# A decoder block in float32: the second feed-forward block starts on its first token half while the mixer's last six row tiles are made

## The chip, the cores and the metric

The kernel runs on one core of a Trainium2 chip. The time is the device time of one execution in microseconds (us); lower is better. Five engines work side by side, each through its own list of instructions in order: TensorE (PE) multiplies, VectorE (DVE) and ScalarE (ACT) work elementwise, GpSimd (POOL) does the rotary arithmetic and starts some transfers, SyncE (SP) starts most transfers. They wait for one another through semaphores that the program names.

## The reference

One layer on x of 1024 tokens by 1024 features, with three gated residual steps and a final modulated norm:

```python
h = modulate(rmsnorm(x, g_ffn1), sh1, sc1); x = x + 0.5 * gt1 * swiglu(h, w1, w3, w2)      # first feed-forward block
h = modulate(rmsnorm(x, g_mix),  sh2, sc2); x = x + gt2 * hybrid_mixer(h, ...)             # attention heads | short convolution
h = modulate(rmsnorm(x, g_ffn2), sh3, sc3); x = x + 0.5 * gt3 * swiglu(h, w1', w3', w2')   # second feed-forward block
out = modulate(rmsnorm(x, g_final), shf, scf)
```

`swiglu` is (silu(h w1) * (h w3)) w2 with 2816 hidden features. The mixer projects h, runs four heads of causal differential attention (two softmax maps each) over blocks of 128 queries, runs a gated convolution on the other half of the width, and multiplies both by one output projection `w_out`.

## The kernel before, in words

x is held transposed in `X`: two token halves of 512, each as eight chunks of 128 features by 512 tokens. A float32 operand is held as a high part (a rounded copy, made by ACT) and a low part (the remainder, made by DVE by subtracting), and each product is three matmuls: high by high, high by low, low by high. The mixer's weights come as 32 units of 128 x 1024 (`units`), loaded by SP into a ring of three (`Mr`) and split into `Mh` and `Ml`; the last two, `U_WO2` and the one behind it, are the rows of `w_out` for heads 2 and 3.

A head of attention is eight steps (`body`, L839 on ACT, L1341 on DVE, L1729 on PE). In step i, DVE makes the weighted difference of the two softmax maps (`difference`, L1326: into one buffer, so it waits until PE has turned the previous one) and the row maxima of the next step (L1310, L1312); ACT makes the next exponentials, copies turned blocks from PSUM (`DT`, L866) and squares an output block (L821); PE makes scores, turns the difference (L1795) and multiplies by the values. PE fills its gaps with projections of the next head and with row tiles (`out_job`) of the previous head's output projection; the last head has no next head, so it has only the row tiles of unit `U_WO2`, eleven in the steps and five behind them.

Behind the last head come the 16 row tiles of the last unit, eight for each token half. DVE adds each to `X` (`add_out`, L1211), ACT squares it (`square`, L689), DVE sums the squares (L1180). When a half is complete PE makes the mean (`mean`), ACT the root (L693), DVE the reciprocal spread over a tile (L1187, L1189), and PE broadcasts it (`bcast`). Then the second feed-forward block begins: ACT and DVE split its first eight weight tiles from `Raw` into `Wh` and `Wl` (`prep_hi` L553, `prep_lo` L919). DVE scales each chunk of `X` by the broadcast (`nm`, L1004), ACT applies shift and scale twice, into the high part and back into `X` (`b_chunk`, L605), and DVE makes the low part (`b_chunk_lo`, L1010).

`plain_group` multiplies those eight tiles by the chunks, first token half 0 (banks 0 to 3), then half 1 (banks 4 to 7), chunk by chunk, 12 matmuls each. Everything behind it uses sums and differences of quarters of the operand (`t_add` L1020, `t_hi` L614, `t_lo` L1026) and is made pass by pass, numbered t = 8, 9, 10 and on; DVE and ACT make its operands in a fixed order behind the 16 chunks: the gate products of the first group (`plain_silu` L575, `plain_mul` L962), four quarter sums, and weight tiles between them. Pass 10 also waits until ACT has copied the result of pass 8 out of PSUM (L588), and that copy stands behind weight tiles 11 to 14 on ACT.

The order on each engine is the order in which this code is written; no planner is used.

Of the kernel before, what the change touches and what calls it, by code (L numbers as in the profile page):

```python
# [5 lines left out]
F32 = mybir.dt.float32  # L6
F32R = mybir.dt.float32r
ALU = mybir.AluOpType
# [133 lines left out]
def program(nc, up_w, down_w, units, ada, x_t, cols_d, lam_d, rope_d, square_d, out_t):  # L142
    ctx = ExitStack()
    with ctx:
# [130 lines left out]

        def raw_of(u, j):

            return Raw[:, 2 * (u % 2) + j // 2, j % 2, :]

# [78 lines left out]
        def _(sp):  # L358
            def load_up(ph, u):
                for f in range(GF):  # L360
                    n = 2 * (u % 2) + f
                    if u >= 4:
                        sp.wait_ge(w_lo, N_FFN * ph + at_up(u - 2, 6) + 1)
                    elif u >= 2:
                        sp.wait_ge(w_lo, N_FFN * ph + 5 + u)
                    elif ph:
                        sp.wait_ge(pv_done, HEADS * QB)
                    sp.dma_start(flat(Raw[:, n, :, :]), up_w[ph, u, f]).then_inc(up_loaded[n], 16)

# [162 lines left out]
        def _(act):  # L532
            def prep_hi(ph, o):

                slot = o % SLOTS
                if o < 8:
# [3 lines left out]
                    act.wait_ge(up_loaded[2 * u + f], 16 * (NG * ph + 1))  # L540
                    src = raw_of(u, 2 * f + kh)
                else:
# [73 lines left out]
            def up(ph):  # L616
                for c in range(NH * KT):
                    b_chunk(ph, c)
# [53 lines left out]
            def split_hi(n, wait, value):  # L672

                act.wait_ge(wait, value)
                act.wait_ge(raw_loaded[n % RING], 16 * (n // RING + 1))
                nc.scalar.activation(Mh[:, n % RING, :], Mr[:, n % RING, :], ACT.Copy).then_inc(hi_done, 1)

# [155 lines left out]
            def body(hh, nq, ny, prev, nxt):  # L833
# [3 lines left out]
                for i in range(QB):  # L837
# [36 lines left out]
                    if rotated:  # L874
                        exchange(j, 0, TmpA[:, 1, :])
                    if rotated and j % 2:
                        split_hi(nq + 3 + j // 2, job_done, J + j + 1)
                if prev and nxt and ny + 3 < UNITS:
                    split_hi(ny + 3, job_done, J + 20)

# [21 lines left out]
            up(1)  # L902
# [4 lines left out]
        def _(dve):  # L907
            def prep_lo(ph, o):

                slot = o % SLOTS  # L910
                if o < 8:
                    src = raw_of(o % 2, 2 * (o % 4 // 2) + o // 4)
# [116 lines left out]
            def up(ph):  # L1029
                if ph:  # L1030
                    nm(ph, 0)
                    nm(ph, 1)
                for c in range(NH * KT):
                    if ph and c + 2 < NH * KT:
# [96 lines left out]
            def split_lo(n):  # L1131

                dve.wait_ge(hi_done, n + 1)
                nc.vector.tensor_tensor(Ml[:, n % RING, :], Mr[:, n % RING, :], Mh[:, n % RING, :].bitcast(F32),
                                        ALU.subtract).then_inc(lo_done, 1)

# [204 lines left out]
            def body(hh, nq, ny, prev, nxt):  # L1341
# [4 lines left out]
                for i in range(QB):  # L1346
# [9 lines left out]
                    if nxt and i - 1 in steps and steps.index(i - 1) % 2:  # L1356
                        split_lo(nq + 3 + steps.index(i - 1) // 2)
# [7 lines left out]
                if prev and nxt and ny + 3 < UNITS:  # L1365
                    split_lo(ny + 3)

# [11 lines left out]
            for h in range(NH):  # L1379
                o_lo(h, 4 + h, GDONE["att"] + (HEADS - 1) * NH)  # L1380
            for t in range(NH * KT):
                add_out(JOBS["end"] - 16, 1, t, t % BANKS)
# [5 lines left out]
                if t == KT + 5:  # L1388
                    spread(4)
            for o in range(4):  # L1390
                prep_lo(1, o)
            spread(5)
            for o in range(4, 8):
                prep_lo(1, o)
            up(1)
# [4 lines left out]
        def _(pe):  # L1400
# [15 lines left out]
            def plain_group(ph):  # L1416

                for h in range(NH):
                    for k in range(KT):
                        pe.wait_ge(b_lo, 24 * ph + KT * h + k + 1)  # L1420
                        which, kk = operand(h, k)
                        for j in range(4):
# [12 lines left out]
                            elif h == 1 and k == KH - 1 and j == 3:  # L1435
                                made.then_inc(half_used, 1)

            def plain_free(ph, h, j):

                if h == 0:  # L1440
                    if ph and j == 0:
                        pe.wait_ge(evac, EVAC["end"])
                    elif ph == 0 and j == 0:
                        pe.wait_ge(row_done, 1)
                elif j == 0:
                    if ph == 0:
                        pe.wait_ge(mod_done, 2)
# [115 lines left out]
            def out_job(bank, ns, t):  # L1563

                h, d = t // KT, t % KT
                for f, n in enumerate(ns):
                    s, w = n % RING, blk(d)
                    mm(PS[:, bank, :], Mh[:, s, w], Gh[:, f, half(h)], f == 0, False)
                    mm(PS[:, bank, :], Mh[:, s, w], Gl[:, f, half(h)], False, False)
                    made = mm(PS[:, bank, :], Ml[:, s, w], Gh[:, f, half(h)], False, f == len(ns) - 1)  # L1570
                made.then_inc(job_done, 1)

            def mean(q):
# [240 lines left out]
            pe.wait_ge(lo_done, U_WO2 + 2)  # L1814
            for t in range(NH * KT):
                if t % KT == 0:
                    pe.wait_ge(g_ready, GDONE["end"] - NH + t // KT + 1)
                if t == 4:
                    pe.wait_ge(g_ready, GDONE["end"])
                if t >= BANKS:  # L1820
                    pe.wait_ge(evac, EVAC["end"] - 16 + t - BANKS + 1)
                out_job(t % BANKS, (U_WO2 + 1,), t)
                if t == KT + 3:
                    mean(4)
                if t == KT + 7:
                    bcast(4)
            mean(5)
            bcast(5)
            up(1)
# [82 lines left out]
```

## Time and profile before

| | us |
|---|---|
| median of 3 runs (lowest, highest) | 1990.77 (1989.86, 1991.44) |
| the profiled execution, its own time | 1988.9 |
| its span, first to last instruction | 1987.1 |
| PE busy in the span | 1850.6 (93%) |
| DVE busy | 1286.5 (65%) |
| ACT busy | 782.1 (39%) |

The granted clock of TensorE has a mean of 0.967 of full speed over the span. The page's chain of waits, followed back from the last instruction, lies on PE for 82% of the span and on DVE for 8%. So the time is PE's work and the places where PE waits; how long PE waits at one place is read in that place, and what ended the wait stands in brackets behind a row of the timeline.

### The profile page before, as it was taken

How to read it: one execution, taken by the hardware profiler on the slowest of the kernel's cores; microseconds unless marked ns; L12 is line 12 of the kernel's file. 1: busy time of each engine (PE TensorE's matmuls, PEld its weight loads, DVE VectorE, ACT ScalarE, POOL GpSimd, SP SyncE). 2: the span in 40 equal slices, each digit the busy share in tenths (PEclk: the TensorE clock that was granted, in tenths of full speed). 3: DMA queues.
4: the chain of work that ended last, by engine and by line, in shares of the span. 5: the costliest groups of instructions: out<-in, count | busy, mean ns of one | idle time of the engine just before them, and what ended most of it. 6: DMA issues, size and time to landing. Idle time of an engine off the chain costs nothing.

```text
span 1987.1 us, 22946 instructions
## 1 busy us (share of the span) xinstructions
PE 1850.6 (93%) x8248; PEld 1479.4 (74%) x8248; DVE 1286.5 (65%) x1978; ACT 782.1 (39%) x1401; POOL 260.1 (13%) x400
## 2 busy tenths in 40 slices
PE   3699999999999997999998998789999999999996
PEld 0578888888788885878876675567888888878885
DVE  2787777777576775444325767787766666657676
ACT  2543333333344554211125545474333333334445
POOL 1012111121110000000303330001211111121000
PEclk8799999999999998999999998989999999999998
DMA  7136565565675421101211100223545454387432
GB/s 302 43 117 217 203 213 199 204 216 210 205 235 148 117 71 47 64 32 54 64 43 43 43 21 2 92 89 133 196 175 177 167 188 168 135 273 213 133 94 85
DMA packets 100496, 269.76 MB, mean 136 GB/s; under 512 B 13088, under 2 KB 13472, under 8 KB 100256
## 3 DMA queue, kind: packets, MB, share of 16 engines
q1 hardware_dynamic: 60976, 144.20, 21.1%
q0 software_dynamic: 33728, 115.37, 17.3%
q10 hardware_dynamic: 5680, 8.73, 1.5%
q8 instruction: 66, 1.08, 0.2%
q14 instruction: 46, 0.38, 0.1%
HBM read 209.53 MB, written 54.53 MB: 133 GB/s over the span
## 4 chain that ended last, share of the span: by engine, by line
PE 82%; DVE 8%; ACT 3%; DMA 2%; issue 2%; ACTq 1%; POOL 1%; DVEq 0%; POOLq 0%
PE PS L1406 58%; PE PS L1402 22%; DMA X<-x_t 1%; DVE X L1211 1%; DVE NMax L1312 1%; ACTq L787 1%; PE PS L1795 1%; DMA TmpA<-TmpA 1%; DVE X L1090 1%; DVE SqSum L1180 0%; ACTq L716 0%; DVE Wl L919 0%; POOL TmpA L510 0%; ACT TmpG L708 0%; DVE AdaSum L1157 0%
## 5 line engine op out<-in xcount | busy, mean ns | idle before, releaser
L1406 PE MATMUL PS<-Bh,Wh 128*128 128x512 f32 x1120 | 442.7, 395 | 5.5 <-ACT T L588 5.5
L1406 PE MATMUL PS<-Bl,Wh 128*128 128x512 f32 x1120 | 442.0, 395 | 0.0
L1406 PE MATMUL PS<-Bh,Wl 128*128 128x512 f32 x1120 | 441.3, 394 | 0.0
L1406 PEld LDWEIGHTS PS<-Bh,Wh 128*128 128x128 f32 x1120 | 210.6, 188 | 57.5 <-DVE Wl L919 6.3
L1406 PEld LDWEIGHTS PS<-Bh,Wl 128*128 128x128 f32 x1120 | 210.5, 188 | 50.3
L1406 PEld LDWEIGHTS PS<-Bl,Wh 128*128 128x128 f32 x1120 | 210.7, 188 | 49.1
L1406 PE MATMUL PS<-Wh 128*128 128x512 f32 x616 | 240.3, 390 | 1.6 <-DVE T L985 1.6
L1406 PE MATMUL PS<-Wh,Wl 128*128 128x512 f32 x616 | 239.7, 389 | 0.0
L1406 PE MATMUL PS<-Wl,Wh 128*128 128x512 f32 x616 | 239.7, 389 | 0.0
L951 DVE TENSOR_TENSOR Wl<-RawB,Wh 128x512 fp32r<-128x512 f32 x154 | 106.5, 692 | 136.3 <-ACT Wh L563 135.1
L563 ACT ACTIVATE Wh<-RawB 128x512 fp32r<-128x512 f32 x154 | 97.3, 632 | 235.0 <-PE PS L1406 235.0
L588 ACT ACTIVATE T<-PS 128x512 f32<-128x512 f32 x120 | 71.7, 598 | 266.6 <-PE PS L1406 266.6
L919 DVE TENSOR_TENSOR Wl<-Sums,Wh 128x512 fp32r<-128x512 f32 x160 | 110.2, 689 | 90.9 <-ACT Wh L553 90.8
L1402 PE MATMUL PS<-Hh,Mh 128*128 128x512 f32 x320 | 131.9, 412 | 4.1 <-DVE Hl L1204 3.0
L1406 PEld LDWEIGHTS PS<-Wh 128*128 128x128 f32 x616 | 115.7, 188 | 26.1 <-DVE T L985 2.5
L919 DVE TENSOR_TENSOR Wl<-Raw,Wh 128x512 fp32r<-128x512 f32 x136 | 92.4, 688 | 65.0 <-ACT Wh L553 64.7
L1406 PEld LDWEIGHTS PS<-Wh,Wl 128*128 128x128 f32 x616 | 115.6, 188 | 24.0
L1406 PEld LDWEIGHTS PS<-Wl,Wh 128*128 128x128 f32 x616 | 115.7, 188 | 24.0
L553 ACT ACTIVATE Wh<-Sums 128x512 fp32r<-128x512 f32 x160 | 98.2, 623 | 78.5 <-DVE Sums L937 54.0
L1402 PE MATMUL PS<-Hl,Mh 128*128 128x512 f32 x320 | 128.1, 400 | 0.0
L1402 PE MATMUL PS<-Hh,Ml 128*128 128x512 f32 x320 | 127.7, 399 | 0.0
L975 DVE TENSOR_TENSOR T<-T,PS 128x512 f32<-128x512 f32 x120 | 82.2, 685 | 45.6 <-PE PS L1406 42.7
(169 smaller groups left out, 2918.6 us busy)
## 6 DMA issues: line engine op xcount, KB each, us to landing
Raw<-up_w SPq DMA_DIRECT2D x88, 512.0 KB, 5.7
Ada<-ada POOLq DMA_DIRECT2D x72, 512.0 KB, 4.0
g_dram<-T SPq DMA_DIRECT2D x88, 256.0 KB, 2.4
W2s<-down_w POOLq DMA_DIRECT2D x88, 256.0 KB, 4.7
s_dram<-W2s POOLq DMA_DIRECT2D x88, 256.0 KB, 2.5
GQ<-g_dram POOLq DMA_DIRECT2D x88, 256.0 KB, 3.5
RawB<-s_dram SPq DMA_DIRECT2D x88, 256.0 KB, 2.9
RawB<-down_w SPq DMA_DIRECT2D x66, 256.0 KB, 2.7
```

The lines of the kernel that those rows point to most:

```text
L553: nc.scalar.activation(Wh[:, slot, :], src, ACT.Copy).then_inc(w_hi, 1)
L563: nc.scalar.activation(Wh[:, 4 + m % 4, :], RawB[:, m % 8, :], ACT.Copy).then_inc(w_hi, 1)
L588: nc.scalar.activation(T[:, 4 * w + q, :], PS[:, x + (j == 1), :], ACT.Copy).then_inc(acopy, 1)
L787: act.dma_start(to[a:a + 32, :], TmpA[a ^ 32:(a ^ 32) + 32, slot, :]).then_inc(shifted[j % 2], 16)
L919: nc.vector.tensor_tensor(Wl[:, slot, :], src, Wh[:, slot, :].bitcast(F32), ALU.subtract).then_inc(w_lo, 1)
L951: nc.vector.tensor_tensor(Wl[:, 4 + m % 4, :], RawB[:, m % 8, :], Wh[:, 4 + m % 4, :].bitcast(F32), ALU.subtract).then_inc(w_lo, 1)
L975: nc.vector.tensor_tensor(T[:, 4 * w + q, :], T[:, 4 * w + q, :], PS[:, x + (j != 4), :], ALU.add)\
L1090: nc.vector.scalar_tensor_tensor(X[:, h, k, :], PS[:, (Y_BANKS if i % 2 else X_BANKS)[d], :], Gate[:, 2 * ph, k:k + 1], X[:, h, k, :], ALU ...
L1211: nc.vector.scalar_tensor_tensor(X[:, h, d, :], PS[:, bank, :], Gate[:, n, d:d + 1], X[:, h, d, :], ALU.mult, ALU.add).then_inc(evac, 1)
L1312: nc.vector.tensor_reduce(NMax[:, c:c + 1], scores(c, 0, i + 1), AX.X, ALU.max, negate=True)\
L1402: return nc.tensor.matmul(out, lhs, rhs, start=first, stop=last)
L1406: return nc.tensor.matmul(out, lhs, rhs, start=first, stop=last, skip_group_check=True)
```

## The change

Four things change together.

1. The first loads of the second block's weights (2 x 2 transfers) go to a new buffer `First`, and SP starts them when the last projection of the last head is made, not when all attention is done.
2. The eight splits into `Wh` and `Wl` move from behind the last row tiles into the last head: one `prep_hi` at the end of each of the eight steps on ACT, one `prep_lo` at the end of each step on DVE, which waits for it.
3. The last weight unit is split into `Gh[:, 1]` and `Gl[:, 1]` instead of the ring, at the end of the head before the last, since the ring's place is overwritten by the second block's operand while the last row tiles still read the unit.
4. PE makes 10 of the last 16 row tiles, then the mean and broadcast of half 0, then begins `plain_group`: ahead of each of its first six chunks stands one of the six row tiles left (banks 4 and 5 in turn). The mean of half 1 stands ahead of chunk 7 and its broadcast behind it. ACT and DVE follow: in the loop over the eight chunks of half 0 stand the six squares, additions and sums, and DVE's `spread(5)` stands between the low parts of chunks 6 and 7. The chunks of half 1 follow.

```diff
+        First, _ = place("First", [P, 4, 2, HALF], like=h0_at + 8 * K)
...
+        def unit_place(n):
+            if n == UNITS - 1:
+                return Gh[:, 1, :], Gl[:, 1, :]
+            return Mh[:, n % RING, :], Ml[:, n % RING, :]
+
+        def out_bank(t):
+            return t % BANKS if t < KT else 4 + t % 2
...
-                    elif u >= 2:
-                        sp.wait_ge(w_lo, N_FFN * ph + 5 + u)
+                    elif ph and u < 2:
+                        sp.wait_ge(job_done, LAST_PROJECTION)
...
+                    to = First if ph and u < 2 else Raw
+                    sp.dma_start(flat(to[:, n, :, :]), up_w[ph, u, f]).then_inc(up_loaded[n], 16)
...
             def up(ph):
-                for c in range(NH * KT):
+                for c in range(KT * ph, NH * KT):
                     b_chunk(ph, c)
...
+                    if not nxt:
+                        prep_hi(1, i)
+                if prev and nxt:
+                    if ny + 3 < UNITS:
+                        split_hi(ny + 3, job_done, J + 20)
+                    else:
+                        split_hi(UNITS - 1, k_moved, HEADS - 1)
...
-            for t in range(NH * KT):
+            def out_square(t):
                 act.wait_ge(evac, EVAC["end"] - NH * KT + t + 1)
                 square(4 + t // KT, t % KT)
-                if t == KT + 3:
+
+            for t in range(KT + 2):
+                out_square(t)
+                if t == KT:
                     root(4)
-            for o in range(4):
-                prep_hi(1, o)
+            for c in range(KT):
+                b_chunk(1, c)
+                if c < 6:
+                    out_square(KT + 2 + c)
             root(5)
-            for o in range(4, 8):
-                prep_hi(1, o)
...
+                    if not nxt:
+                        prep_lo(1, i)
+                if prev and nxt:
+                    split_lo(min(ny + 3, UNITS - 1))
...
+            for t in range(KT + 2):
+                last_out(t)
+            spread(4)
+            nm(1, 0)
+            nm(1, 1)
+            for c in range(KT):
+                b_chunk_lo(1, c)
+                if c < 6:
+                    last_out(KT + 2 + c)
+                    nm(1, c + 2)
+                elif c == 6:
+                    spread(5)
...
             def plain_group(ph):
                 for h in range(NH):
                     for k in range(KT):
+                        if ph and h == 0 and k < 6:
+                            last_out(KT + 2 + k)
+                        if ph and h == 0 and k == KT - 1:
+                            mean(5)
                         pe.wait_ge(b_lo, 24 * ph + KT * h + k + 1)
...
+                    if ph and h == 0:
+                        bcast(5)
...
+            for t in range(KT + 2):
+                last_out(t)
+            mean(4)
+            bcast(4)
             up(1)
```

What the order of instructions becomes at three places. First ACT in steps 4 and 5 of the last head (`PR` exponentials, `O` output block, `DT` turned blocks, `Junk` the square; two lines of `DT` are two turns by PE). Before:

```order
L809 ACTIVATE PR,Sum<-PS,NMax 128x768 x2
L815 ACTIVATE O<-PS,RSum 128x128
L866 ACTIVATE DT<-PS 128x512
L866 ACTIVATE DT<-PS 128x128
L821 ACTIVATE Junk,SqO<-O 128x128
L809 ACTIVATE PR,Sum<-PS,NMax 128x896 x2
```

Now:

```order
L825 ACTIVATE PR,Sum<-PS,NMax 128x768 x2
L831 ACTIVATE O<-PS,RSum 128x128
L882 ACTIVATE DT<-PS 128x512
L882 ACTIVATE DT<-PS 128x128
L837 ACTIVATE Junk,SqO<-O 128x128
L569 ACTIVATE Wh<-First 128x512
L825 ACTIVATE PR,Sum<-PS,NMax 128x896 x2
```

The high part of a weight tile stands behind the copies of the turned blocks and the square. On DVE in steps 5 and 6 of that head, now (`X` are the row tiles' additions, the last line the next difference):

```order
L1336 TENSOR_REDUCE NMax<-PS 128x1
L1235 SCALAR_TENSOR_TENSOR X<-PS,Gate,X 128x512 x3
L943 TENSOR_TENSOR Wl<-First,Wh 128x512
L1343 RECIPROCAL RSum<-Sum 128x2
L1345 SCALAR_TENSOR_TENSOR Ratio<-RSum,LamS,Sum 128x1
L1350 SCALAR_TENSOR_TENSOR PR<-PR,Ratio 128x896
```

The line with `First` is new: the low part, which needs ACT's high part, stands ahead of the reciprocal, the ratio and the difference of the next step. Last, DVE where half 0 ends, now (`Bl` low parts of chunks 5, 6, 7 of half 0 and then, as `BlB`, chunk 0 of half 1; `X<-X,PS` the scaling `nm`; `Spread` belongs to half 1):

```order
L1034 TENSOR_TENSOR Bl_59<-X,Bh_58 128x512
L1235 SCALAR_TENSOR_TENSOR X<-PS,Gate,X 128x512
L1204 TENSOR_TENSOR SqSum<-SqSum,Sq 128x512 x2
L1028 TENSOR_TENSOR X<-X,PS 128x512
L1034 TENSOR_TENSOR Bl_59<-X,Bh_58 128x512
L1211 RECIPROCAL Inv<-Root 128x4
L1213 COPY Spread<-Inv 128x512
L1034 TENSOR_TENSOR Bl_59<-X,Bh_58 128x512
L1028 TENSOR_TENSOR X<-X,PS 128x512 x3
L1034 TENSOR_TENSOR BlB_65<-X,BhB_64 128x512
```

Before, the last addition, sum and spread all stood ahead of the first scaling, and the 16 chunks followed without a break; now they stand among the chunks, with the scaling of half 1 behind its own spread.

## Rows read from the trace of the kernel before

**Rows 1.** Stretches: length, then busy PE, PEld, DVE, ACT, POOL; clock; DMA share; GB/s.
```profile
1218.00:1270.00 52.00, 40.19 (x196) 28.65 (x195) 33.62 (x65) 26.66 (x69) 0.00 (x0) 0.84 0.00 1
1277.57:1307.12 29.55, 19.11 (x80) 15.34 (x80) 28.38 (x48) 16.97 (x30) 0.00 (x0) 0.77 0.47 174
1330.08:1361.16 31.08, 29.07 (x126) 23.23 (x124) 27.15 (x30) 14.17 (x18) 3.22 (x6) 1.00 0.26 86
1361.88:1987.10 625.22, 607.25 (x2660) 495.14 (x2660) 420.85 (x643) 243.19 (x421) 80.62 (x150) 0.98 0.49 166
```

**Rows 2.** Timeline of PE: start, us, instruction, [idle before <- what ended it].
```profile
1288.54 1.05 PE L1402 MATMUL PS<-Mean,SqSum 128*128 128x1 f32 x8 [2.46 <-DVE SqSum L1180]
...
1295.57 1.16 PE L1402 MATMUL PS<-Square,Spread 128*128 128x128 f32 x8 [1.52 <-DVE Spread L1189]
...
1301.84 2.07 PE L1402 MATMUL PS<-Square,Spread 128*128 128x128 f32 x8 [1.09 <-DVE Spread L1189]
...
1307.12 0.79 PE L1402 MATMUL PS<-Bh,Wh 128*128 128x512 f32 x1 [3.21 <-DVE Bl L1010]
...
1331.28 0.39 PE L1402 MATMUL PS<-BhB,Wh 128*128 128x512 f32 x1
...
1361.88 0.66 PE L1406 MATMUL PS<-Bh,Wh 128*128 128x512 f32 x1 [2.74 <-ACT T L588]
```

**Rows 3.** Timeline of ACT, last head: end of the squares of steps 4, 5, 6.
```profile
1247.07 0.19 ACT L821 ACTIVATION_READ_ACCUMULATOR Junk<-O 128x1 f32 x1
...
1254.97 0.19 ACT L821 ACTIVATION_READ_ACCUMULATOR Junk<-O 128x1 f32 x1
...
1262.63 0.19 ACT L821 ACTIVATION_READ_ACCUMULATOR Junk<-O 128x1 f32 x1
```

**Rows 4.** Timeline of DVE, last head: differences, and maxima that waited for scores.
```profile
1240.77 0.15 DVE L1319 RECIPROCAL RSum<-Sum 128x2 f32<-128x2 f32 x1
...
1241.22 0.89 DVE L1326 SCALAR_TENSOR_TENSOR PR<-PR,Ratio 128x640 f32<-128x640 f32 x1
...
1246.76 1.02 DVE L1326 SCALAR_TENSOR_TENSOR PR<-PR,Ratio 128x768 f32<-128x768 f32 x1 [0.62 <-PE PS L1795]
...
1248.39 0.30 DVE L1310 TENSOR_TENSOR PS<-PS,Square 128x128 f32<-128x128 f32 x1 [0.61 <-PE PS L1402]
...
1254.56 1.15 DVE L1326 SCALAR_TENSOR_TENSOR PR<-PR,Ratio 128x896 f32<-128x896 f32 x1 [0.56 <-PE PS L1795]
...
1256.40 0.30 DVE L1310 TENSOR_TENSOR PS<-PS,Square 128x128 f32<-128x128 f32 x1 [0.69 <-PE PS L1402]
...
1262.12 1.28 DVE L1326 SCALAR_TENSOR_TENSOR PR<-PR,Ratio 128x1024 f32<-128x1024 f32 x1 [1.00 <-PE PS L1795]
```

**Rows 5.** Timeline of PE, last head: the turn of the last difference.
```profile
1265.38 1.06 PE L1795 MATMUL PS<-Square,PR 128*128 128x128 f32 x4
```

**Rows 6.** Timeline of ACT: eight weight splits' first four, squares, chunks, gate, copy.
```profile
1291.89 0.63 ACT L689 ACTIVATE Sq<-X 128x512 f32<-128x512 f32 x1 [0.76 <-DVE X L1211]
...
1298.01 2.17 ACT L553 ACTIVATE Wh<-Raw 128x512 fp32r<-128x512 f32 x4
...
1304.82 0.81 ACT L605 ACTIVATE Bh<-X,Mod,Scale 128x512 fp32r<-128x512 f32 x1 [1.69 <-DVE X L1004]
...
1327.54 1.28 ACT L575 ACT_TABLE_LOAD   x1
...
1329.38 0.60 ACT L575 ACTIVATE T<-PS 128x512 f32<-128x512 f32 x1 [0.56 <-PE PS L1402]
...
1361.16 0.57 ACT L588 ACTIVATE T<-PS 128x512 f32<-128x512 f32 x1
```

**Rows 7.** Timeline of DVE: an addition, four weight splits, the first gate product.
```profile
1291.11 0.75 DVE L1211 SCALAR_TENSOR_TENSOR X<-PS,Gate,X 128x512 f32<-128x512 f32 x1
...
1298.75 2.49 DVE L919 TENSOR_TENSOR Wl<-Raw,Wh 128x512 fp32r<-128x512 f32 x4
...
1330.08 0.69 DVE L962 TENSOR_TENSOR T<-T,PS 128x512 f32<-128x512 f32 x1 [1.83 <-PE PS L1402]
```

More of the change, by code:

```diff
@@ L274, in operand, with raw_of @@
             return ((0, 5), ("B12", 3))[h][k // KH], k % KH
[L276 to L278 removed]
+        def raw_of(u, j, ring=Raw):
+            return ring[:, 2 * (u % 2) + j // 2, j % 2, :]
+        def unit_place(n):
[4 more added lines that the diff above has]
+            return t % BANKS if t < KT else 4 + t % 2
         def source(u, j):
@@ L540, in prep_hi @@
                     act.wait_ge(up_loaded[2 * u + f], 16 * (NG * ph + 1))
-                    src = raw_of(u, 2 * f + kh)
+                    src = raw_of(u, 2 * f + kh, First if ph else Raw)
                 else:
@@ L911, in prep_lo @@
                 if o < 8:
-                    src = raw_of(o % 2, 2 * (o % 4 // 2) + o // 4)
+                    src = raw_of(o % 2, 2 * (o % 4 // 2) + o // 4, First if ph else Raw)
                 else:
@@ L1030, in up @@
                 if ph:
-                    nm(ph, 0)
-                    nm(ph, 1)
-                for c in range(NH * KT):
+                    nm(ph, KT)
+                    nm(ph, KT + 1)
+                for c in range(KT * ph, NH * KT):
                     if ph and c + 2 < NH * KT:
@@ L1133, in split_lo @@
                 dve.wait_ge(hi_done, n + 1)
-                nc.vector.tensor_tensor(Ml[:, n % RING, :], Mr[:, n % RING, :], Mh[:, n % RING, :].bitcast(F32),
-                                        ALU.subtract).then_inc(lo_done, 1)
+                high, low = unit_place(n)
+                nc.vector.tensor_tensor(low, Mr[:, n % RING, :], high.bitcast(F32), ALU.subtract).then_inc(lo_done, 1)
             def g_lo(slot, h, count):
@@ L1355, in body @@
                             o_lo(h, (4 if nxt else 6) + h, GDONE["att"] + hh * NH - NH)
-                    if nxt and i - 1 in steps and steps.index(i - 1) % 2:
+                    if nxt and i - 1 in steps and steps.index(i - 1) % 2 and nq + 3 + steps.index(i - 1) // 2 < UNITS - 1:
                         split_lo(nq + 3 + steps.index(i - 1) // 2)
@@ L1380, in _, with last_out @@
                 o_lo(h, 4 + h, GDONE["att"] + (HEADS - 1) * NH)
-            for t in range(NH * KT):
-                add_out(JOBS["end"] - 16, 1, t, t % BANKS)
+            def last_out(t):
+                add_out(JOBS["end"] - 16, 1, t, out_bank(t))
                 q, d = 4 + t // KT, t % KT
@@ L1441, in plain_free @@
                     if ph and j == 0:
-                        pe.wait_ge(evac, EVAC["end"])
+                        pe.wait_ge(evac, EVAC["end"] - KT)
                     elif ph == 0 and j == 0:
@@ L1445, in plain_free @@
                 elif j == 0:
-                    if ph == 0:
+                    if ph:
+                        pe.wait_ge(evac, EVAC["end"])
+                    else:
                         pe.wait_ge(mod_done, 2)
@@ L1566, in out_job, with last_out @@
                 for f, n in enumerate(ns):
[L1567 to L1570, printed above, removed]
+                    high, low = (a[:, blk(d)] for a in unit_place(n))
+                    mm(PS[:, bank, :], high, Gh[:, f, half(h)], f == 0, False)
+                    mm(PS[:, bank, :], high, Gl[:, f, half(h)], False, False)
+                    made = mm(PS[:, bank, :], low, Gh[:, f, half(h)], False, f == len(ns) - 1)
                 made.then_inc(job_done, 1)
+            def last_out(t):
+                if t % KT == 0:
+                    pe.wait_ge(g_ready, GDONE["end"] - NH + t // KT + 1)
+                if t == 4:
+                    pe.wait_ge(g_ready, GDONE["end"])
+                if t >= BANKS:
+                    freed = t - BANKS if t < KT else (4 + t % 2 if t < KT + 2 else t - 2)
+                    pe.wait_ge(evac, EVAC["end"] - NH * KT + freed + 1)
+                out_job(out_bank(t), (U_WO2 + 1,), t)
             def mean(q):
@@ L1814, in _ @@
             pe.wait_ge(lo_done, U_WO2 + 2)
[L1815 to L1828, printed above, removed]
+            for t in range(KT + 2):
+                last_out(t)
+            mean(4)
+            bcast(4)
             up(1)
```

18 lines of the change are left out of this document (4 added, 14 removed).

## The prediction

> **What bounds the kernel now.** I read the busy times by stretch first, then the PE timeline between the last head and the second feed-forward block, then ACT and DVE over the same time. Over the last 625 us PE is busy for 607 [rows 1]: whatever is late when pass 10 starts arrives at the end almost whole, as at most 18 us of idle time are left to take it back. In the stretch that the change is aimed at, from the first of the last 16 row tiles (1277.57) to the first matmul of the second block (1307.12), PE is busy 19.1 of 29.6 us, in waits of 2.46, 1.52, 1.09 and 3.21 us among others [rows 1, 2]. But DVE is busy for 28.4 of them [rows 1]: the waits of PE there are DVE's work, and the change moves DVE's work about without taking any away. Before that lies the last head: PE busy 40 of 52 us, DVE 34, ACT 27 [rows 1]. It looks as if it had room, but each step is a chain through all three engines, and there the order counts, not the busy share. Behind it lies the place where PE waits next: pass 10 waits 2.74 us for ACT's copy [rows 2], which ends a run of 31.1 us from the first gate product, in which DVE is busy 27.2 [rows 1, 6, 7].
>
> **Part 1, the splits in the last head.** DVE's low part needs ACT's high part, and ACT makes that behind the copies of the turned difference and the square. So the difference of step i+1 now waits for the end of ACT's step i, where before it started as soon as PE had turned the difference of step i. Price of one step: from the end of the square, 0.63 for the high part (four take 2.17, and a square of that shape alone takes 0.63) [rows 6], 0.69 for the low part (four take 2.49) [rows 7], 0.45 for reciprocal and ratio, from 1240.77 to 1241.22 [rows 4], 1.77 in all. The squares of steps 4, 5 and 6 end at 1247.26, 1255.16 and 1262.82 [rows 3]. So the differences of steps 5, 6 and 7 would start at 1249.03, 1256.93 and 1264.59, and they started at 1246.76, 1254.56 and 1262.12 [rows 4]: 2.27, 2.37 and 2.47 late. These add up from step to step, since a late difference makes late maxima, exponentials, copies and square. What a step takes back is a wait that vanishes: the maxima behind the differences of steps 5 and 6 waited 0.61 and 0.69 for scores [rows 4]. That leaves 1.66 + 1.68 + 2.47 = 5.8. The differences of steps 3 and 4 stand in the same order; I count 1.7 each, 3.4. Those of steps 1 and 2 I count as hidden by the root and the turned output of the head before. At the end, the last turn starts at 1265.38 [rows 5], 1.98 after the last difference ended (1262.12 + 1.28): that slack goes too. 5.8 + 3.4 - 2.0 = **+7.2 us**. From both sides: 0, if all of it vanished in waits; 7 x 2.47 = 17.3, if nothing did. No gain is possible, as nothing leaves this head. The edits beside it I cost at nothing: the loads of `First` start a head earlier than before, and in the last head, where they are first read, the DMA engines have nothing else (share 0.00 [rows 1]), and on SP only the stores of x, far later, are queued behind their wait. The last unit's split moves by part of a head, and DVE's half of it (twice the width of a weight tile, at most 2 x 0.69 [rows 7]) stands ahead of the next head's first difference, whose step waits for the root in any case.
>
> **Part 2, from the first of the 16 row tiles (call it 0) to pass 10.** Before, that is 1361.88 - 1277.57 = 84.3 us [rows 2]. Now:
> - The mean of half 0 comes at 11.0 as before, because DVE's additions and sums of eight tiles set it [rows 2]. Mean 1.05; the root is now not behind squares of half 1, so the spread comes 1.09 later as it did for half 1; broadcast 1.16 [rows 2]: 14.3. From a broadcast's end to the first matmul (1303.91 to 1307.12) it takes 3.21 [rows 2]: **17.5**, where before it was 29.6. That is the gain the change is after, 12 us.
> - Six chunks with a row tile each. PE needs 15 matmuls x 0.228 (607.25 / 2660) [rows 1] = 3.42. DVE and ACT go round in a ring: low part 0.69, addition 0.75 [rows 7], square 0.63, two activations (1327.54 - 1304.82) / 16 = 1.42 [rows 6], together 3.49, as the square of tile c must be done before ACT takes chunk c+1. With handovers 3.6: 21.6, so 39.1.
> - Chunk 6 (12 matmuls, 2.74), the mean of half 1 (1.05), its spread (1.09), and then the low part of chunk 7 (0.69), which is queued on DVE behind that spread: PE waits. Chunk 7 2.74, broadcast 1.16: 48.6. Then again 3.21 with nothing for PE to do: half 1 begins at **51.8**, where before it began at 53.7 (1331.28) [rows 2]. Of 12 us, 2 are left.
> - But the chunks of half 1 can't be scaled before 48.6. ACT starts 0.91 after a broadcast (1303.91 to 1304.82) and needs 8 x 1.42: its table load for the gate comes at 60.9, where it came at 50.0 (1327.54) [rows 6]. DVE and ACT are 11 us late with everything that pass 8 and on need.
> - From the table load to the first gate product 2.54, less the 0.56 that ACT waited for PE, which is now long done [rows 6, 7]: 62.9. From there to ACT's copy 31.1 us passed, in which DVE had 27.2 of work [rows 1]; its other waits were for PE, and vanish. So the copy comes at 90.1 and pass 10, 0.72 later, at **90.8**: 90.8 - 84.3 = **+6.5 us**. Bounds: -2.4, if only PE counted there (51.8, 96 matmuls, passes 8 and 9, and the old wait of 2.74: 81.9); +10.4, if DVE's waits stayed.
>
> **The clock.** In the stretch from 1277.57 the granted clock is 0.77 of 2.4 GHz, so part of it ran at 1.2 GHz, with PE waiting between small matmuls; the same broadcast took 1.16 and then 2.07 [rows 1, 2]. The new waits round chunk 7 may do the same: 0.9 for the broadcast and, at double, 2.7 for the chunk, 0 to 3.7. I take the middle, **+1.9**.
>
> **The sum.** 7.2 + 6.5 + 1.9 = +15.6 us. The profiled execution took 1988.9 us (1987.1 in the span), so 2004.5 for one like it; the median of the runs is 1.9 above it, and to the median I predict 1990.8 + 15.6 = **2006.4 us**.
>
> **Rivals.**
> 1. The last head has room for the splits. For it: DVE is idle for 18 and ACT for 25 of its 52 us [rows 1]. Against it: the rows of three steps, where the difference started right at the end of a turn. Then +6.5 + 1.9: 1999.2.
> 2. PE sets the pace, as the change intends: the spread and the second broadcast hide, DVE's lateness is taken up by its waits. Half 1 would begin at 17.5 + 6 x 3.42 + 2 x 2.74 + 1.05 + 1.16 = 45.7, 8.0 earlier: with nothing lost in the head 1982.8. Against it: DVE has 28.4 us of work in 29.6 already. Something between this and rival 1 would be no change.
> 3. The lower clock spreads into the last head. There the granted clock is 0.84 already [rows 1], and PE would wait some 2 us more in each step. Two turns and a row tile stand in a step's chain; the last turn took 1.06 for four blocks [rows 5], and if that was the lower level it is 0.5 at the upper. About 1 us more in each of five steps, and the full 3.7 behind: 2006.4 + 5 + 1.8 = 2013.2. The Trainium skill, "TensorE: Matmul & The Clock Gate", section "What's actually happening", says that the throttled rate is the default and activity releases it: by that rule rival 3 is what longer waits bring, and the trace agrees in so far as the clock is below full in both stretches where PE waits.
>
> **How the numbers follow.** My case, +11 to +19 (2002 to 2010): 0.58. Rival 1 (1996 to 2002): 0.17. Rival 3 (2010 to 2016): 0.16. Rival 2: 0.05. No change, within 0.2% or 4 us, which is about what a measurement of this kernel can tell: 0.04. So faster 0.05, same 0.04, slower 0.91. The range leaves out rival 2, no change, and the outer ends of rivals 1 and 3: 1998 to 2014.
>
> **What would show it.** In the changed kernel's trace: DVE's low parts from `First` in steps 3 to 6 wait for ACT, and the differences of steps 5 to 7 follow one another at about 9 us instead of 7.7; the last head is 7 us longer. From the first of the 16 row tiles, the second block's first matmul comes at about 17.5, half 1 at about 52, with waits of PE of some 1.8 ahead of chunk 7 and 3.2 behind the broadcast; ACT's gate table load comes at 61; and PE waits some 11 us at pass 10, on ACT's copy, where it waited 2.74. I am wrong if the differences keep their distance, or if pass 10 waits no longer than before.

## The result, and the profile after

The changed kernel takes 2007.47 us in the median (2006.74 to 2011.03, 4 runs), the kernel before took 1991.11 beside it (1989.86 to 1991.75). The ratio is 1.0087, 95% interval 1.0069 to 1.0104: slower by 16.4 us, where 15.6 were forecast, inside the range of 1998 to 2014. The profiled execution is the slowest of the four: 2011.03 us, 2009.2 in the span, 22.1 over the span of before.

The busy times by stretch of the changed kernel, same columns as [rows 1]: the end of the last head from the last turn on, from the first of the 16 row tiles to the second block's first matmul, from the first gate product to ACT's copy, and from pass 10 to the end.

```profile
1273.34:1288.34 15.00, 11.87 (x48) 8.85 (x48) 6.50 (x10) 5.99 (x13) 0.00 (x0) 0.71 0.00 0
1288.34:1308.62 20.28, 14.30 (x50) 10.84 (x50) 14.31 (x24) 7.98 (x13) 0.00 (x0) 0.68 0.35 130
1356.32:1383.37 27.05, 23.71 (x101) 18.82 (x99) 26.79 (x30) 13.74 (x18) 3.22 (x6) 0.98 0.31 114
1384.09:2009.20 625.11, 607.19 (x2660) 495.02 (x2660) 420.66 (x643) 243.15 (x421) 80.63 (x150) 0.98 0.50 166
```

From pass 10 to the end it is 625.11 us, before it was 625.22 [rows 1]. So everything was lost ahead of pass 10, and nothing came back behind it. The first matmul of the block does come sooner behind the first row tile, 20.28 instead of 29.55 us, and from the first gate product on DVE has no more idle time: 26.79 of 27.05 us.

DVE in steps 5 to 7 of the last head, timeline of the changed kernel, for [rows 4]. Its low part of a weight split (L943) now stands ahead of each difference (L1350):

```profile
1251.97 0.69 DVE L943 TENSOR_TENSOR Wl<-First,Wh 128x512 fp32r<-128x512 f32 x1 [1.99 <-ACT Wh L569]
...
1253.03 1.02 DVE L1350 SCALAR_TENSOR_TENSOR PR<-PR,Ratio 128x768 f32<-128x768 f32 x1
...
1261.30 0.69 DVE L943 TENSOR_TENSOR Wl<-First,Wh 128x512 fp32r<-128x512 f32 x1 [2.03 <-ACT Wh L569]
...
1262.35 1.15 DVE L1350 SCALAR_TENSOR_TENSOR PR<-PR,Ratio 128x896 f32<-128x896 f32 x1
...
1270.74 0.69 DVE L943 TENSOR_TENSOR Wl<-First,Wh 128x512 fp32r<-128x512 f32 x1 [2.99 <-ACT Wh L569]
...
1271.99 1.29 DVE L1350 SCALAR_TENSOR_TENSOR PR<-PR,Ratio 128x1024 f32<-128x1024 f32 x1 [0.23 <-DVE Ratio L1345]
```

The differences are 9.32 and 9.64 us apart, where they were 7.80 and 7.56. The waits for PE behind which they stood before are gone; in their place DVE waits 2 to 3 us for ACT's high part. PE's turns, for which these differences waited in [rows 4], now end well ahead of them:

```profile
1250.49 0.33 PE L1848 MATMUL PS<-Square,PR 128*128 128x128 f32 x1 [3.23 <-ACT DT L882]
...
1259.60 0.44 PE L1848 MATMUL PS<-Square,PR 128*128 128x128 f32 x2 [0.69 <-ACT DT L882]
...
1268.48 0.90 PE L1848 MATMUL PS<-Square,PR 128*128 128x128 f32 x3 [3.15 <-ACT DT L882]
```

They end at 1250.82, 1260.04 and 1269.38, so the buffer stood free for 2.2, 2.3 and 2.6 us before the next difference started.

PE from the last turn to pass 10, timeline of the changed kernel, for [rows 2] and [rows 5]:

```profile
1273.34 1.12 PE L1848 MATMUL PS<-Square,PR 128*128 128x128 f32 x4
...
1303.48 2.08 PE L1435 MATMUL PS<-Square,Spread 128*128 128x128 f32 x8 [1.02 <-DVE Spread L1213]
...
1308.62 0.80 PE L1435 MATMUL PS<-Bh,Wh 128*128 128x512 f32 x1 [1.78 <-DVE Bl L1034]
...
1317.89 0.51 PE L1435 MATMUL PS<-Bh,Wh 128*128 128x512 f32 x1 [0.16 <-DVE Bl L1034]
...
1332.73 0.50 PE L1435 MATMUL PS<-Bh,Wh 128*128 128x512 f32 x1 [0.83 <-DVE Bl L1034]
...
1338.21 0.50 PE L1435 MATMUL PS<-Bh,Wh 128*128 128x512 f32 x1 [1.63 <-DVE Bl L1034]
...
1341.11 1.05 PE L1435 MATMUL PS<-Square,Spread 128*128 128x128 f32 x8
...
1345.22 0.50 PE L1435 MATMUL PS<-BhB,Wh 128*128 128x512 f32 x1 [3.06 <-DVE BlB L1034]
...
1351.47 0.79 PE L1435 MATMUL PS<-BhB,Wh 128*128 128x512 f32 x1 [3.88 <-DVE X L1028]
...
1384.09 0.47 PE L1439 MATMUL PS<-Bh,Wh 128*128 128x512 f32 x1 [4.06 <-ACT T L604]
```

These are the last turn, the broadcast of half 0, chunks 0, 2, 6 and 7 of half 0, the second broadcast (of half 1), the start of half 1, a wait inside its first chunk, and pass 10. ACT in the same stretch, for [rows 6]: the table load for the gate and the copy that pass 10 waits for.

```profile
1354.34 1.28 ACT L591 ACT_TABLE_LOAD   x1
...
1383.37 0.57 ACT L604 ACTIVATE T<-PS 128x512 f32<-128x512 f32 x1
```

Pass 10 starts 22.2 us later than before. In this one execution they divide so: 0.6 were there ahead of the last head (two differences of DVE, 1210.70 against 1210.07); 9.2 more came up to the last difference; 1.9 went back, as the last turn now starts 0.06 behind the end of that difference, not 1.98; 2.8 between the last turn and the first row tile (15.00 against 12.19); 11.4 between the first row tile and pass 10 (95.75 against 84.31). The 2.8, and some 2 of the 11.4, are the lower clock of this execution (below; D, in the same order up to half 1, has 93.8 in place of the 95.8); the medians don't have all of it.

### The profile page after: what moved, and what is told of

The parts are those of the page before. It is cut to its first block, busy times and chain, and to the rows that moved or that the text cites. A ratio compares the mean times of both kernels' runs of the same rounds, so it can differ in the third digit from the quotient of the medians.

```text
span 2009.2 us, 22947 instructions
## 1 busy us (share of the span) xinstructions
PE 1862.9 (93%) x8248; PEld 1484.6 (74%) x8248; DVE 1285.8 (64%) x1978; ACT 781.6 (39%) x1401; POOL 259.6 (13%) x400
## 4 chain that ended last, share of the span: by engine, by line
PE 79%; DVE 9%; ACT 5%; issue 2%; DMA 2%; ACTq 1%; POOL 1%; DVEq 0%; POOLq 0%
PE PS L1439 58%; PE PS L1435 21%; DMA X<-x_t 1%; DVE NMax L1336 1%; DVE X L1235 1%; PE PS L1848 1%; DMA TmpA<-TmpA 1%; ACTq L803 1%; DVE X L1044 1%; DVE PR L1350 1%; DVE X L1114 1%; DVE Wl L943 1%; ACT X L621 0%; ACTq L732 0%; DVE X L1028 0%
## 5 line engine op out<-in xcount | busy, mean ns | idle before, releaser
L943 DVE TENSOR_TENSOR Wl<-Sums,Wh 128x512 fp32r<-128x512 f32 x160 | 110.2, 689 | 91.4 <-ACT Wh L569 91.1
L1439 PEld LDWEIGHTS PS<-Wh 128*128 128x128 f32 x616 | 115.6, 188 | 26.3 <-DVE T L1009 2.5
L943 DVE TENSOR_TENSOR Wl<-Raw,Wh 128x512 fp32r<-128x512 f32 x128 | 87.3, 688 | 64.5 <-ACT Wh L569 64.1
L999 DVE TENSOR_TENSOR T<-T,PS 128x512 f32<-128x512 f32 x120 | 82.2, 685 | 45.8 <-PE PS L1439 43.0
```

Of the source, the lines that this page charges most:

```text
L999: nc.vector.tensor_tensor(T[:, 4 * w + q, :], T[:, 4 * w + q, :], PS[:, x + (j != 4), :], ALU.add)\
L1439: return nc.tensor.matmul(out, lhs, rhs, start=first, stop=last, skip_group_check=True)
```

## The experiments

Theory: the price comes in two parts, 7 to 8 us in the last head, because DVE waits there for ACT, and 8 to 9 behind it, because ACT's and DVE's work for half 1 can't start before a broadcast that now comes late. Rivals: the head has room; the instructions themselves are the price; TensorE sets pass 10. The table has every kernel; the last four columns are from its profiled execution: from the difference of step 1 to that of step 7, from the first of the 16 row tiles to the block's first matmul and to pass 10, and PE's wait ahead of pass 10.

| kernel | median us | ratio to before (95%) | head, 1 to 7 | first matmul | pass 10 | its wait |
|---|---|---|---|---|---|---|
| before | 1989.8 to 1991.1 | | 37.4 | 29.6 | 84.3 | 2.74 |
| changed | 2007.5 | 1.0087 (1.0069 to 1.0104) | 45.6 | 20.3 | 95.8 | 4.06 |
| A: early splits alone | 1994.7 | 1.0020 (1.0012 to 1.0029) | 46.3 | 26.3 | 80.8 | 2.74 |
| B: low parts a step later | 1999.2 | 1.0046 (1.0034 to 1.0058) | 38.0 | 18.2 | 93.6 | 4.08 |
| C: splits taken back | 2002.4 | 1.0058 (1.0045 to 1.0071) | 36.2 | 22.0 | 97.8 | 3.92 |
| D: fourth bank later | 2007.8 | 1.0088 (1.0075 to 1.0101) | 46.2 | 18.3 | 93.8 | 10.11 |
| E: two tiles a chunk | 1995.8 | 1.0027 (1.0016 to 1.0038) | 45.6 | 19.6 | 80.7 | 5.56 |
| F: A and B | 1988.7 | 0.9993 (0.9984 to 1.0002) | 37.7 | 27.1 | 83.0 | 2.74 |
| G: E and B | 1988.3 | 0.9987 (0.9978 to 0.9996) | 36.8 | 18.2 | 81.0 | 5.58 |
| H: G, sums earlier | 1984.9 | 0.9975 (0.9965 to 0.9985) | 38.2 | 18.2 | 79.1 | 3.35 |
| I: F, sums earlier | 1986.5 | 0.9985 (0.9976 to 0.9994) | 38.0 | 26.3 | 82.2 | 2.73 |
| J: before, sums earlier | 1989.6 | 1.0000 (0.9991 to 1.0009) | 37.1 | 29.5 | 84.2 | 2.74 |

**A: early splits alone.** Part 1 with the transition of before. The edit takes part 2 back, here PE's side of it:

```diff
-            for t in range(KT + 2):
+            for t in range(NH * KT):
                 last_out(t)
-            mean(4)
-            bcast(4)
+                if t == KT + 3:
+                    mean(4)
+                if t == KT + 7:
+                    bcast(4)
+            mean(5)
+            bcast(5)
             up(1)
...
```

> Part 1 by itself: the eight splits stand in the last head as in the change, but the transition is that of before (all 16 row tiles, both means and broadcasts, then the block). Theory (the splits hold up the last head, and the transition of before had hidden them): the first of the 16 row tiles comes 7 to 10 us later than before, first matmul of the block still about 29 us behind it, so the time is 7 to 10 us over before (about 1998 to 2001 us). Rival (the last head has room for them): within 2 us of before. Rival (they cost, but their old place cost as much): first tile 7 to 10 us later, first matmul of the block 3 to 5 us earlier relative to it, in all 3 to 6 us over before.

It is 4.2 us over before: 9.0 more in the head, of which the slack at the last turn takes back 1.9, and 3.3 less up to the first matmul. The theory was wrong on the second half, and its last rival right: the old place of the splits cost too. DVE in the kernel before, the second four low parts and the first scalings of half 0 (L1004):

```profile
1301.70 2.49 DVE L919 TENSOR_TENSOR Wl<-Raw,Wh 128x512 fp32r<-128x512 f32 x4
1304.11 1.27 DVE L1004 TENSOR_TENSOR X<-X,PS 128x512 f32<-128x512 f32 x2
```

and in A, the spread of half 1 and the first scalings (L1024):

```profile
1312.47 0.43 DVE L1209 COPY Spread<-Inv 128x512 f32<-128x512 f32 x1
1312.82 1.88 DVE L1024 TENSOR_TENSOR X<-X,PS 128x512 f32<-128x512 f32 x3
```

The scalings of half 0 need only the first broadcast, long done by then. Before, 2.4 us of splits stood ahead of them; in A they follow the spread at once, beside PE's second broadcast.

**B: low parts a step later.** The changed kernel, with the same instructions, DVE's low part of step i queued behind the difference of step i + 1:

```diff
-                    if not nxt:
-                        prep_lo(1, i)
+                    if not nxt and i:
+                        prep_lo(1, i - 1)
...
+            prep_lo(1, QB - 1)
             for h in range(NH):
                 o_lo(h, 4 + h, GDONE["att"] + (HEADS - 1) * NH)
```

> The changed kernel with one edit: VectorE takes the low part of a split one step later, behind the next difference and maxima, when ScalarE's high part has long been there; the last one stands ahead of the low parts of the head's output. The same work on the same engines. Theory (what costs is VectorE standing in wait for ScalarE's high part between two differences, not the 0.6 us of work): the differences of steps 5 to 7 are again 7.6 to 8.2 us apart, the first of the 16 row tiles comes 7 to 9 us earlier than in the changed kernel, the time falls by 7 to 9 us to about 1999 us. Rival (the work itself is the price, 0.6 us on each engine in every step): the time falls by 1 to 2 us.

8.3 us less than the changed kernel. DVE in B, low parts and differences of steps 5 to 7:

```profile
1245.98 0.68 DVE L943 TENSOR_TENSOR Wl<-First,Wh 128x512 fp32r<-128x512 f32 x1
...
1247.02 1.02 DVE L1350 SCALAR_TENSOR_TENSOR PR<-PR,Ratio 128x768 f32<-128x768 f32 x1
...
1253.83 0.68 DVE L943 TENSOR_TENSOR Wl<-First,Wh 128x512 fp32r<-128x512 f32 x1
...
1254.88 1.15 DVE L1350 SCALAR_TENSOR_TENSOR PR<-PR,Ratio 128x896 f32<-128x896 f32 x1
...
1260.89 0.68 DVE L943 TENSOR_TENSOR Wl<-First,Wh 128x512 fp32r<-128x512 f32 x1
...
1262.35 1.28 DVE L1350 SCALAR_TENSOR_TENSOR PR<-PR,Ratio 128x1024 f32<-128x1024 f32 x1 [0.45 <-PE PS L1849]
```

Not one low part waits, and the differences are 7.86 and 7.47 us apart again. The price in the head was the wait, and the work itself is nearly free. The Trainium skill, "PSUM — Partial Sum Buffer", section "Engine vs sequencer instructions", calls the queues of ScalarE and VectorE strictly first in, first out; the trace agrees: in the changed kernel each difference stood behind a low part that waited 1.99 to 2.99 us, while its own buffer had been free for 2.2 to 2.6 us when it started.

**C: splits taken back** out of the last head, with the new transition:

```diff
             for t in range(KT + 2):
                 last_out(t)
             spread(4)
+            for o in range(8):
+                prep_lo(1, o)
```

and on ACT the eight high parts behind `root(4)`; both loops' copies in the head are gone.

> The changed kernel with the eight splits taken out of the last head: ScalarE makes the high parts behind the root of half 0, VectorE the low parts behind the spread of half 0, ahead of the first scaling. Theory (the head is as it was before, 8 us shorter, as in the run with the low parts a step later; the splits now stand on the chain in the transition: 8 times 0.6 us is 4.9 on VectorE, of which its wait of 2.2 for the broadcast covers a part, so 2.7 come on top): the differences of steps 5 to 7 stand 7.5 to 7.8 us apart, the first matmul of the block 2 to 3.5 us later relative to the first tile than in the changed kernel, the time near 2002 us (2000 to 2004). Rival (the transition has room for them as well): near 1999 us, the time of the run with the low parts a step later. Rival (the head's loss wasn't the splits): 2008 or more.

5.1 us under the changed kernel and 3.2 over B, as the theory had it: the head is as short as before, and the first matmul comes at 22.0, 3.8 behind B. Behind the changed kernel it is 1.8, short of the 2 to 3.5 expected; that profile had the lower clock there. DVE and PE in C:

```profile
1291.87 4.91 DVE L943 TENSOR_TENSOR Wl<-First,Wh 128x512 fp32r<-128x512 f32 x8 [0.40 <-ACT Wh L569]
```
```profile
1299.71 0.80 PE L1435 MATMUL PS<-Bh,Wh 128*128 128x512 f32 x1 [4.83 <-DVE Bl L1034]
```

PE waits 4.83 us there, in B 1.78. In the changed order DVE's work ahead of chunk 0 is on the path, so the splits can't stay there for nothing.

**D: fourth bank later.** In half 1, TensorE leaves the fourth bank of a chunk for three chunks later. That bank holds the broadcast of half 1, and can't be written before DVE's last scaling, the cause of the 3.88 us at 1351.47.

```diff
-                        for j in range(4):
+                        todo = [(k, j) for j in range(4)]
+                        if ph and h == 1:
+                            todo = [(k, j) for j in range(3)] + [(k - 3, 3)] * (k >= 3)
+                            if k == KT - 1:
+                                todo += [(kk, 3) for kk in range(KT - 3, KT)]
+                        for kc, j in todo:
...
```

> The changed kernel with one edit: in half 1 TensorE makes the sums of the fourth bank three chunks later than those of the other three, so that it need not wait for VectorE's last scaling before it goes on with the first chunk. Theory (ScalarE and VectorE, whose work of some 41 us starts with the broadcast of half 1, set the start of pass 10): the wait of 3.88 us in half 1 goes, TensorE's wait ahead of pass 10 grows from 4 to 8 to 11 us, and the time stays within 1.5 us of the changed kernel (2006 to 2009). Rival (TensorE sets it, and the wait and the lower clock behind it cost): the time falls by 4 to 6.5 us, to about 2001 to 2003.5.

The time stays (2007.8). PE in D, start of half 1 and pass 10:

```profile
1339.92 0.50 PE L1435 MATMUL PS<-BhB,Wh 128*128 128x512 f32 x1 [3.06 <-DVE BlB L1034]
...
1378.80 0.77 PE L1439 MATMUL PS<-Bh,Wh 128*128 128x512 f32 x1 [10.11 <-ACT T L604]
```

The wait in half 1 is gone, and the one ahead of pass 10 has grown from 4.06 to 10.11. From the second broadcast's end to ACT's copy, TensorE has 10 us to spare: ACT and DVE set pass 10, and a wait of PE in that stretch costs nothing as long as it is shorter than that.

**E: two tiles a chunk.** Two row tiles ahead of each of chunks 0 to 2, the mean of half 1 ahead of chunk 3, its broadcast ahead of chunk 4, ACT and DVE likewise:

```diff
-                        if ph and h == 0 and k < 6:
-                            last_out(KT + 2 + k)
-                        if ph and h == 0 and k == KT - 1:
-                            mean(5)
+                        if ph and h == 0 and k < 3:
+                            last_out(KT + 2 + 2 * k)
+                            last_out(KT + 3 + 2 * k)
+                        if ph and h == 0 and k == 3:
+                            mean(5)
+                        if ph and h == 0 and k == 4:
+                            bcast(5)
...
-                    if ph and h == 0:
-                        bcast(5)
```

> The changed kernel with another order in the transition: two row tiles stand ahead of each of chunks 0 to 2 instead of one ahead of each of chunks 0 to 5, the mean of half 1 ahead of chunk 3, its broadcast ahead of chunk 4, VectorE's and ScalarE's instructions likewise. The same work. Theory (the broadcast of half 1 sets when ScalarE and VectorE start on half 1, and with it pass 10): the broadcast comes some 16 us earlier relative to the first tile (near 37 instead of 53), half 1 starts without a wait, ScalarE's load of the gate table near 50 instead of 66, pass 10 at 79 to 84 instead of 95.8; the time falls by 9 to 16 us, to about 1991 to 1998. Rival (TensorE's own work sets pass 10): the time falls by 4 us at most, the length of the wait ahead of pass 10. Rival (VectorE can't keep up with two tiles to a chunk): TensorE waits 1 to 2 us ahead of each pair, the time falls by 5 to 8.

11.6 us less. PE in E: block's first matmul, second broadcast, start of half 1, pass 10.

```profile
1306.59 0.50 PE L1440 MATMUL PS<-Bh,Wh 128*128 128x512 f32 x1 [1.19 <-DVE Bl L1037]
...
1322.14 1.05 PE L1440 MATMUL PS<-Square,Spread 128*128 128x128 f32 x8
...
1334.22 0.39 PE L1440 MATMUL PS<-BhB,Wh 128*128 128x512 f32 x1
...
1367.67 0.77 PE L1444 MATMUL PS<-Bh,Wh 128*128 128x512 f32 x1 [5.56 <-ACT T L604]
```

With the first row tile at 1286.96, the broadcast comes at 35.2 instead of 52.8, pass 10 at 80.7 instead of 95.8, and between the block's first matmul and pass 10 PE doesn't wait at all. So the transition's loss was not that row tiles stand among the chunks but that they, the mean and the broadcast behind them were spread over all eight. How much of it an earlier mean and broadcast alone would give back, with one tile a chunk, no run separates.

**F and G: both repairs together**, B's edit with A's transition and with E's.

> The splits in the last head with the low parts a step later, and the transition of before without them: no row tile is put among the chunks. Theory (the two effects add: the splits alone gave 1994.7, the step later takes 8 off): about 1986.5 us (1985 to 1988.5), 3 to 5 us under before. Rival (what the splits left in the transition was made up elsewhere, or the head's end and the transition share a wait): 1989 to 1992, as before.

> The changed kernel with both edits: two row tiles ahead of each of chunks 0 to 2, and the low parts of the splits a step later. Theory (the effects add, 11.7 and 8.3 us): about 1987.5 us (1986 to 1990), 1 to 4 us under before; pass 10 starts about 81 us behind the first row tile and waits some 5 us for ScalarE, as with two tiles alone. Rival (they don't add): 1990 to 1993.

G adds up almost (1988.3 for 1987.5). F, at 1988.7 for 1986.5, lies between the theory's range and the rival's, and can't be told from before. Both have a head as short as before, and a transition 1.3 (F) and 3.3 us (G) shorter.

**H, I, J: the sums earlier.** VectorE makes the first sum of X quarters ahead of the last two low parts of half 1, and two sums of raw weights behind the gate products; in G, F and before.

```diff
-                    if j < 4:
+                    if j < 4 and not (ph and o < 10):
                         raw_sum(ph, u, j + 1)
...
+                    if ph and c == NH * KT - 2:
+                        t_add(ph, 0, 1)
                     b_chunk_lo(ph, c)
                 plain_mul(ph, 0)
                 plain_mul(ph, 2)
-                t_add(ph, 0, 1)
+                if ph == 0:
+                    t_add(ph, 0, 1)
+                else:
+                    raw_sum(ph, 2, 1)
+                    raw_sum(ph, 2, 2)
```

> As the kernel with both edits, and VectorE makes the first sum of X quarters (2.35 us) ahead of the last two low parts of half 1, where it waits for ScalarE, and two sums of raw weights right behind the gate products. The same work in another order. Theory (ScalarE's and VectorE's chain sets pass 10, whose wait is 5.6 us with two tiles): pass 10 comes 1 to 2.5 us earlier, the time falls by as much against the kernel with both edits, to about 1985.5. Rival (TensorE's own work sets pass 10): no change. Rival (the gate products, now 1 to 2 us later, hold TensorE's passes 8 and 9): slower by 1 to 2.

> The splits in the last head with the low parts a step later, the transition of before without them (no row tile among the chunks), and the sums earlier. Theory (the shorter wait at pass 10 is all that is left to gain here, 2.74 us in the run without the sums): 1 to 2.7 us under that run's 1988.7, about 1986.5, that is 1 to 2 us over the kernel with two row tiles a chunk and the sums (1984.9), which would be the worth of putting row tiles among the chunks. Rival (that order is worth nothing): 1985 or less. Rival (the sums do nothing here): 1988 to 1990.

> The kernel before, with one edit alone: VectorE makes the first sum of X quarters ahead of the last two low parts of half 1, and two sums of raw weights right behind the gate products. Theory (the chain of ScalarE and VectorE sets pass 10 in the kernel before too, where TensorE waits 2.74 us for it): pass 10 comes 1.5 to 2.7 us earlier, the time falls by 1 to 2.7 us, to about 1988 us. Rival (in the kernel before the chain runs through TensorE's half 1, whose gate operations waited for TensorE): no change.

H is the fastest of all, 5.1 us under before and 3.4 under G, where 1 to 2.5 were expected. Pass 10 in H, and in J:

```profile
1358.72 0.47 PE L1451 MATMUL PS<-Bh,Wh 128*128 128x512 f32 x1 [3.35 <-ACT T L604]
```
```profile
1363.24 0.76 PE L1412 MATMUL PS<-Bh,Wh 128*128 128x512 f32 x1 [2.74 <-ACT T L588]
```

In H the wait fell by 2.2 and pass 10 came 1.9 earlier. The rest of the gap between the two profiles lies in the clock behind pass 10; the first 150 matmuls from there, in G and in H:

```profile
1361.34:1398.85 37.51, 37.51 (x151) 30.20 (x152) 26.29 (x40) 12.84 (x23) 5.94 (x11) 0.92 0.47 162
```
```profile
1358.72:1393.56 34.84, 34.84 (x151) 28.19 (x152) 26.25 (x40) 12.85 (x23) 5.94 (x11) 1.00 0.51 173
```

The granted clock is 0.92 in G and 1.00 in H, worth 2.7 us. That the edit does this is not shown: before had a shorter wait, 2.74, and the lower clock behind it all the same, 36.37 us at 0.95. So the trace gives the edit the 1.9, and how much of the 3.4 in the medians is the clock's stays open; the intervals of G and H overlap. In J nothing moved. One row of ACT in J says why, a gate operation of half 1:

```profile
1352.83 0.60 ACT L575 ACTIVATE T<-PS 128x512 f32<-128x512 f32 x1 [2.38 <-PE PS L1408]
```

In the order of before, ACT and DVE are early enough to wait for TensorE's half 1: its start sets pass 10, 30.6 us later in before, F, I and J alike. The theory of J was wrong, its rival right. In I the wait is 2.73, as in F, so the sums did nothing there either; that I's median is 2.2 under F's is more than the trace accounts for, and stays unexplained (the intervals overlap).

## Why the prediction was right, and where it was not

**What bounds the kernel.** Held: from pass 10 to the end, lateness arrived whole.

**Part 1, the splits in the last head.** Forecast +7.2; undone by one step (B) it is 8.3 in the medians. Steps 5, 6 and 7 were put at 1.66 + 1.68 + 2.47 = 5.8; the distances grew by 2.10, 1.52 and 2.08, 5.7 together. Steps 1 to 4 were less well sized: 1 and 2 counted as hidden, 3 and 4 at 1.7 each; step 2's distance grew by 1.33, step 3's by nothing, step 4's by 1.33. The slack of 1.98 at the last turn went, as said. From the last difference of the head before to the last of this one it is 9.24 us more, and the forecast added up to 9.2: so close by luck, as steps 1 and 2, counted as nothing, brought 2.3, and steps 3 and 4, counted at 3.4, brought 1.2. The last unit's split, costed at nothing, costs 0.4: in B step 1's difference is 15.05 us behind the last one of the head before, where it was 14.70. What the step did not weigh was that the same splits cost something in their old place too (A): 3.3 us in the order of before. It did not enter the sum, since the new order was worked out from nothing, but a reader who keeps part 1 and drops part 2 needs it.

**Part 2, to pass 10.** Forecast +6.5, and 1.9 for the clock: 8.4. With the head repaired (B) it is 8.7 in the medians and 9.3 in the profile. B's milestones, behind the first row tile, against the forecast: first matmul 18.2 (17.5), half 1 at 54.7 (51.8), gate table 63.8 (60.9), copy 92.9 (90.1), pass 10 at 93.6 (90.8). From half 1 on all are late by 2.8 or 2.9, so the run through ACT and DVE was right to 0.1 us; the 2.8 arose earlier. The waits of 1.63 ahead of chunk 7 and 3.06 behind the broadcast were forecast as 1.8 and 3.2.

**The step that failed:** "PE waits some 11 us at pass 10". It waited 4.06. The forecast had half 1 run through once begun, and missed a wait that stood in the code before: the fourth bank of half 1 waits for all 16 scalings. Before, DVE scaled well ahead and it never showed; with scalings that start at the broadcast it is 3.88 us, and TensorE ran at the lower clock behind it: 12 matmuls took 5.3 us (1351.47 to 1356.75, granted clock 0.50), at 0.228 each [rows 1] they take 2.7. That is 6.4 of the 7 us. It changed no time because it fell into TensorE's spare time: take it away (D), and the forecast wait is there, 10.11.

**The clock.** The size was near, the place wrong. The 1.9 were meant for chunk 7 and the second broadcast, which ran at the full rate (granted clock 1.00 from 1338.21 to 1345.00, 1.05 us for the broadcast). The lower clock was at the start (0.51 from 1300 to 1313): chunks 0 and 1 took 9.27 us with their tiles (1308.62 to 1317.89), the next four 3.71 each, as against 3.6 forecast for each. So it is in part luck that the sum came within 0.8 us of the measured 16.4: the 1.9 stand for a loss at another place.

**Rivals.** Rival 1, room in the head, fell with B and C. Rival 2, that TensorE sets the pace, fell with D; in E's order half 1 does begin at 47.3, near the rival's 45.7, but pass 10 still waits 5.56 for ACT. Rival 3, the lower clock in the last head, is in the profiled execution in part: 2.8 us at the head's end, where the granted clock was 0.71 and before 0.96. It is not of the change, however: see the last section. From the head's first difference to its last turn it was 0.83 in both kernels (1217.72 to 1265.38 before, 1220.01 to 1273.34 now), so the longer waits of those steps brought no lower clock.

## What to carry to other kernels

An instruction that takes over from another engine should stand in its queue one step behind the one that feeds it: here the same eight instructions cost 8.3 us in one place and next to nothing a few rows on. When work is put among other work to fill a wait, look for the last event of the group it is taken from (here the broadcast of half 1) and at what starts only there: TensorE's first matmul came 9 us sooner behind the first row tile, and that event 28 later. And a wait that never shows in a trace is still in the code: read what each buffer's next writer waits for before moving anything ahead of it.

## What the hardware showed

The same code has the lower clock in different places from run to run. From the difference of step 7 to the first row tile it took 16.35 us in the changed kernel and in E, 13.4 in A and 13.3 in D, whose heads are the same; the granted clock there was 0.69, 0.70, 0.93 and 0.93. PE's last product of values with the turned probabilities, in the changed kernel and in D:

```profile
1276.94 3.78 PE L1435 MATMUL PS<-V,DT 128*128 128x128 f32 x16 [0.69 <-ACT DT L882]
```
```profile
1275.91 2.05 PE L1435 MATMUL PS<-V,DT 128*128 128x128 f32 x16 [0.69 <-ACT DT L882]
```

The Trainium skill, "TensorE: Matmul & The Clock Gate", section "What's actually happening", says that the point where the rate changes varies from run to run, since it depends on where in the gate's own rhythm the work lands. These two rows agree that it varies; the reason they can't show. So 3 us of one profile against another at such a place are no finding, and a difference of 0.2% needs the medians.
